# Extra products on TensorE beside the waits of three norms, in a two-block model on one core

## The edit

A helper `keep_busy(n)` issues n matmuls of the identity (128x128) with the first 256 columns of a table of constants, both float32, into a bank of PSUM that nothing reads at that time. `output` (norms 1 and 4) and the end of `down` (norm 2) call it between the third and the fourth `sums`, and `wide` calls it ahead of its two waits and after its last products, for every norm but norm 5. One of the norms 1 and 4 gets 5 + 2 + 2 + 6 such products, norm 2 gets 4 + 2 + 3 + 6. Nothing is taken out, and no wait is moved.

```diff
+            def keep_busy(n):
+                for _ in range(n):
+                    mm(bank[4 if st["spare"] == 0 else 0][:, 0:S], ident, tabs[:, 0:S], True)
+
             def wide(N):
                 kinds = 4 if N == 2 else 2
+                if N < 5:
+                    keep_busy(2)
                 pe.wait_ge(sem.norm_dve, 2 * NORMS[N] - 1)
                 for n in range(kinds):
                     ins = mm(bank[6][:, n:n + 1], ms_part[:, n * P:(n + 1) * P], tab("sel")[:, 0:1], n == 0)
                     if n == kinds - 1:
                         ins.then_inc(sem.norm_pe, 1)
+                if N < 5:
+                    keep_busy(3 if N == 2 else 2)
                 pe.wait_ge(sem.norm_dve, 2 * NORMS[N])
                 for n in range(kinds):
                     ins = mm(bank[6][:, n * P:(n + 1) * P], stat[:, n:n + 1].broadcast_to([P, P]), ident, n == 0)
                     if n == kinds - 1:
                         ins.then_inc(sem.norm_pe, 1)
+                if N < 5:
+                    keep_busy(6)
 
             def output(n0, g0, N, x0, h_at):
...
                 sums(N, 2)
+                st["spare"] = 0
+                keep_busy(5)
                 sums(N, 3)
                 wide(N)
...
             def down(n0, b, N, x0, units):
...
-                for k in range(2, 4):
-                    sums(N, k)
+                st["spare"] = 1
+                sums(N, 2)
+                if N < 5:
+                    keep_busy(4)
+                sums(N, 3)
                 wide(N)
```

## The computation

```python
# first block
h = rms_norm(x, norm_mix) * (1.0 + sc1) + sh1
x = x + g1 * hybrid_mixer(h, w_in, w_out, ...)
h = rms_norm(x, norm_ffn) * (1.0 + sc2) + sh2          # norm 1 of the kernel
x = x + g2 * conv_glu_ffn(h, w_up, conv_w, conv_b, w_down)
x = rms_norm(x, norm_final)                            # taken into norm 2
# second block
h = rms_norm(x, norm1_w) * (1 + scale1) + shift1       # norm 2
x = x + gate1 * (mix(h @ w_in) @ w_out)
h2 = rms_norm(x, norm2_w) * (1 + scale2) + shift2      # norm 4
x = x + gate2 * (conv_glu(h2 @ w_up) @ w_down)
return rms_norm(x, norm_f_w)                           # norm 5

def rms_norm(x, g):
    return x * lax.rsqrt(jnp.mean(x * x, axis=-1, keepdims=True) + 1e-6) * g
```

## Where the time went without the edit

| | |
|---|---|
| median of 3 executions | 2646.25 us (2640.28 to 2648.36) |
| the profiled execution's own time | 2651.8 us |
| its span in the trace | 2650.0 us |
| PE busy | 2554.6 us (96% of the span) |
| DVE, ACT, POOL busy | 54%, 43%, 46% of the span |
| mean granted TensorE clock | 0.977 of full speed |
| HBM read | 607.98 MB, 230 GB/s over the span |

### Profiler output for the unedited kernel

One profiled execution on the slowest core, in us unless ns is written; L12 is line 12 of the kernel. 1 busy time (PEld: TensorE's weight loads), 2 busy tenths in 40 slices (PEclk: granted clock), 3 DMA queues, 4 the chain that ended last, 5 costly groups with the idle time before them and its releaser, 6 DMA issues.

```text
span 2650.0 us, 48874 instructions
## 1 busy us (share of the span) xinstructions
PE 2554.6 (96%) x19040; PEld 2342.0 (88%) x19040; DVE 1435.3 (54%) x2359; ACT 1127.0 (43%) x1320; POOL 1222.3 (46%) x500
## 2 busy tenths in 40 slices
PE   7999999999899999999999999999999999999998
PEld 5887888889899999998888887789899999998886
DVE  3535242636667777776666434436566575444333
ACT  2252222443444444444444334443444444444443
POOL 2663333567444444444444364547344444444442
PEclk9999999999899999999999799999999999999999
DMA  9963343569577777776776464459566656555653
GB/s 397 391 243 127 132 187 156 226 241 347 210 275 271 267 266 269 269 272 249 286 261 258 142 270 158 153 198 344 192 222 219 245 214 222 183 189 176 196 186 125
DMA packets 140376, 611.85 MB, mean 231 GB/s; under 512 B 15584, under 2 KB 15968, under 8 KB 115680
## 3 DMA queue, kind: packets, MB, share of 16 engines
q1 hardware_dynamic: 140256, 610.14, 62.9%
HBM read 607.98 MB, written 2.10 MB: 230 GB/s over the span
## 4 chain that ended last, share of the span: by engine, by line
issue 46%; PE 31%; POOL 20%; DMA 1%; DVE 1%; POOLq 1%; ACT 0%; DVEq 0%; SPq 0%; ACTq 0%
PE psum L1905 31%; POOL wlo L1714 20%; DMA raw<-wstream 1%; DMA ada_raw<-adastream 0%; DVE xT L2227 0%; POOLq L1711 0%; POOLq L1713 0%; PE psum L2121 0%; ACT whi L1725 0%; DVE psum L2227 0%; DVE gslo L2219 0%; ACT arena L1728 0%; ACT gshi L1725 0%; DVE arena L2321 0%; POOLq L1714 0%
## 5 line engine op out<-in xcount | busy, mean ns | idle before, releaser
L1714 POOL TENSOR_TENSOR wlo<-raw,whi 128x1024 fp32r<-128x1024 f32 x496 | 1222.1, 2469 | 1398.9 <-ACT whi L1725 1398.4
L1905 PE MATMUL psum<-hi_h,whi 128*128 128x256 f32 x4224 | 1211.8, 287 | 15.0 <-issue 8.6
L1725 ACT ACTIVATE whi<-raw 128x1024 fp32r<-128x1024 f32 x760 | 800.6, 1059 | 998.2 <-PE psum L1905 785.9
L1905 PE MATMUL psum<-hi_h,wlo 128*128 128x256 f32 x4224 | 1196.6, 283 | 0.0
L1905 PE MATMUL psum<-lo_h,whi 128*128 128x256 f32 x4224 | 1196.0, 283 | 0.0
L1905 PEld LDWEIGHTS psum<-hi_h,whi 128*128 128x128 f32 x4224 | 805.4, 191 | 24.7 <-issue 13.9
L1905 PEld LDWEIGHTS psum<-hi_h,wlo 128*128 128x128 f32 x4224 | 805.3, 191 | 1.9 <-issue 1.7
L1905 PEld LDWEIGHTS psum<-lo_h,whi 128*128 128x128 f32 x4224 | 804.7, 191 | 0.0
L2219 DVE TENSOR_TENSOR wlo<-raw,whi 128x1024 fp32r<-128x1024 f32 x264 | 379.6, 1442 | 277.6 <-ACT whi L1725 277.6
L2227 DVE SCALAR_TENSOR_TENSOR psum<-ada_raw,cact,psum 128x256 f32<-128x256 f32 x702 | 287.5, 481 | 13.2 <-DMA ada_raw<-adastream 13.2
L1905 PE MATMUL psum<-whi,gshi 128*128 128x512 f32 x704 | 277.4, 394 | 4.0 <-DVE gslo L2219 3.5
(11 more groups left out here) (164 smaller groups left out, 1738.6 us busy)
## 6 DMA issues: line engine op xcount, KB each, us to landing
raw<-wstream SPq DMA_DIRECT2D x760, 512.0 KB, 4.6
ada_raw<-adastream SPq DMA_DIRECT2D x168, 1024.0 KB, 7.0
arena<-adastream SPq DMA_DIRECT2D x24, 1024.0 KB, 17.9
xT<-x_in SPq DMA_DIRECT2D x8, 512.0 KB, 7.0
y_out<-xT SPq DMA_DIRECT2D x4, 512.0 KB, 2.6
gs_pages<-tabs_in SPq DMA_DIRECT2D x2, 512.0 KB, 4.4
gs_pages<-rw_in SPq DMA_DIRECT2D x2, 512.0 KB, 7.8
tabs<-tabs_in SPq DMA_DIRECT2D x1, 738.0 KB, 9.5
```

The costliest lines, as they stand in the source:

```text
L1714: nc.gpsimd.tensor_tensor(wlo[:, q, :], raw[:, q, :], whi[:, q, :].bitcast(F32), ALU.subtract).then_inc(sem.lo_ready, 1)
L1725: return nc.scalar.activation(out_, in_, ACT.Copy, scale=scale)
L1905: return nc.tensor.matmul(o, lhsT, rhs, start=start, stop=stop, skip_group_check=True)
```

## Forecast, written ahead of the run

TensorE, busy 96% of the span, was taken to bound the kernel around these norms. Savings of 7.7 + 3.8 less losses of 1.3 and 2.7 gave 7.5 us saved, so 2639 us, range 2633 to 2648 us.

## Measured

The kernel needs nearly the same time, 0.21% less.

The changed kernel takes 2637.31 us, the median of 20 executions (2634.98 to 2644.89), beside 2643.24 us for the kernel before in 20 executions (2638.37 to 2649.57). The ratio is 0.9979 with a 95% interval of 0.9971 to 0.9987, so 3.4 to 7.7 us are saved, 5.6 us at the middle.

The account below looks back on a forecast made before the run.

Parts of the forecast that it names:

- The extra products hold the clock: Behind norms 1, 2 and 4: clock stays at 1.00 instead of 0.50, bringing back 2.7, 2.6 and 2.4 us, 7.7 in all.
- The norm itself gets 2.5 us shorter over three norms: Inside the three norms: 3.8 us saved on their own products, less 1.3 us (0.4 per norm) for dummy products overrunning waits.
- the 8.4 us that it lists: Norms' own products at half clock: 1.22, 2.08 and 1.22 us for the last set, some 3.9 us for the sets before.
- Norm 1 gives back the 2.7 us that its weight products save: Behind norm 1: TensorE already waits 0.9 us for VectorE's modulation work, so 2.7 us is taken as given back.
- Norm 2 keeps its 2.6 us: Behind norm 2: the 2.6 us price of the low clock comes back, with nothing written off there.
- Norm 4 keeps its 2.4 us: Behind norm 4: the 2.4 us price of the low clock comes back, with nothing written off there.
- The sum of 7.5 us: Whole kernel: 7.7 + 3.8 - 1.3 - 2.7 = 7.5 us saved.
- The way to the other side: At the norms: dummies miss the clock, overrun waits by some 4 us per norm, about 2658 us; slower by over 0.3% 0.09.

## Looking back

### Why the prediction was right in the sum and wrong about where the time is given back

The kernel got 0.21% faster (ratio 0.9979, interval 0.9971 to 0.9987; 2637.31 us where 2639 us was forecast), because products of constants in TensorE's waits keep its granted clock at 1.00 through three norms at which it used to fall to 0.50. With products of 16 columns instead of 256 in the same places TensorE was just as busy, the clock fell to 0.50 all the same, and the kernel took 1.0025 of the time before. So the clock is the cause, not the occupation.

- **The extra products hold the clock: right.** The forecast counted on 1.00 behind all three norms, and the windows show 1.00 there, with about 50 weight products in 6 us instead of 24 to 27.
- **The norm itself gets 2.5 us shorter over three norms (3.8 us of faster products, less 1.3 us of overrun): right.** From the third sums to the first weight product the traces show 1.1, 1.3 and 0.3 us less, 2.6 us in all (2.9 us against the second trace of the kernel before). The forecast's own half of the 8.4 us that it lists would be 4.2 us and not 3.8 us. An extra product was put at 0.5 us; five of them, two records each, took 2.42 us.
- **Norm 1 gives back the 2.7 us that its weight products save: wrong.** The forecast held that VectorE, almost without pause up to TensorE's wait of 0.9 us for its modulation sums, would set the pace. That wait grew only to 1.5 us, and 2.1 to 2.2 us of the saving were still there 103 us later. The step that failed is that VectorE's pace was taken as fixed. In the kernel before, ScalarE's high parts stood in its queue behind a weight conversion that waited for TensorE to free a slab, and VectorE waited for ScalarE. Timelines of ScalarE and then of VectorE in the kernel before:

```profile
697.92 1.06 ACT L1725 ACTIVATE whi<-raw 128x1024 fp32r<-128x1024 f32 x1 [1.22 <-PE psum L1905]
698.88 0.90 ACT L1728 ACTIVATE hi_h<-arena,modc 128x256 fp32r<-128x256 f32 x2
```

```profile
699.81 2.33 DVE L2227 SCALAR_TENSOR_TENSOR lo_h<-arena,modc,hi_h 128x256 fp32r<-128x256 f32 x2 [0.91 <-ACT hi_h L1728]
...
708.71 0.88 DVE L2227 SCALAR_TENSOR_TENSOR lo_h<-arena,modc,hi_h 128x256 fp32r<-128x256 f32 x2 [0.55 <-ACT hi_h L1728]
709.50 0.17 DVE L2421 COPY cw<-conv 128x32 f32<-128x32 f32 x1
```

  A faster TensorE frees the slabs sooner, and the chain over ScalarE to VectorE moves with it. VectorE's first copy of the convolution's constants came 17.14 us after the first weight product (709.50 less 692.36) and comes 15.07 us after it now (704.55 less 689.48); between these two marks VectorE no longer waits for ScalarE. The chain is read from the traces, and no run changes it alone. The copy in the changed kernel:

```profile
704.55 0.17 DVE L2438 COPY cw<-conv 128x32 f32<-128x32 f32 x1
```

- **Norm 2 keeps its 2.6 us: wrong.** From the first weight product to the mixer's 16-column products it took 25.84 us after, 25.54 us before: nothing was kept. TensorE now waits 2.2 us for the low parts that VectorE makes, and a pair of these takes 0.88 us alone, while beside GpSimd's subtractions one pair took 4.41 us and two took 7.29 us. With GpSimd's subtraction cut to 64 of 1024 columns for 12 slabs the stretch took 23.11 us and that wait was gone. The Trainium skill, "SBUF — State Buffer", section "SBUF: two separate sides", says that VectorE and GpSimd share one pair of ports as an exclusive lock, and that a VectorE operation with two SBUF inputs contends for it with a GpSimd operation that reads SBUF; this case agrees, since the pair with two SBUF inputs stretched to 4.41 us while the VectorE operation with one of its inputs in PSUM stayed at 0.86 us beside the same subtraction.
- **Norm 4 keeps its 2.4 us: right.** 2.1 to 2.6 us were still there 103 us later.
- **The sum of 7.5 us: right by luck, since two errors cancel.** 2.7 us were written off at norm 1, where 2.1 to 2.2 us were kept, and norm 2 was to keep 2.6 us, where nothing was kept. The three norms show 6.8 to 7.2 us in the traces, and the runs 3.4 to 7.7 us, so 7.5 us is at the upper edge. The time of 2639 us came out 1.7 us above the measured one because it was counted down from 2646.25 us, the median of three executions, where twenty gave 2643.24 us.
- **The way to the other side was real.** It supposed products that do not hold the clock, at some 4 us per norm. With products of 16 columns that is what happened: 1.9 us at norm 1 and about 4 us at each of the other two were overrun.

### What to carry to other kernels

Where TensorE's clock falls in a short wait, the price stands mostly behind the wait, so count the records at half clock after the work resumes; filler that fits into the waits can buy them back, if the trace shows that it holds the clock (here products of 256 columns did and products of 16 did not) and it ends before the real work is ready. Before writing off or booking such a gain, follow the next wait's chain backwards: if it leads to TensorE again, the chain speeds up with it; if it leads to an engine that another one slows down, the gain ends there. And when two traces differ by three times what the runs do, compare stretches between marks, not spans.

### What the runs showed of the hardware that was not expected

- TensorE can be busy throughout and still get half its clock: 49 records of narrow products and the norm's own in 10.00 us of 10.00 us busy, clock 0.50. With 256 columns instead of 16 in the same places the clock was 1.00, so a full busy share in a profile does not say that the clock is up.
- VectorE's pair of low parts takes 0.88 us alone, and beside GpSimd's back-to-back subtractions two pairs took 7.29 us.
- An idle stretch of 2.87 us in front of the weight products, with the earlier waits filled, was still followed by about 3 us at half clock (0.50 to 0.54) behind each of the three norms, yet the time to the next mark grew by no more than 1.3 us at any of them.
